# A two-layer trunk on one core: the first product of each layer from scaled residuals, and one addition moved ahead

## The chip, the cores and the metric

The kernel runs on one core of a Trainium2 chip. The engines are TensorE (PE, with PEld for its weight loads), VectorE (DVE), ScalarE (ACT), GpSimd (POOL) and SyncE (SP), which issues nearly all DMAs. The metric is the device time of one execution in microseconds (us), the median of the runs.

## What is computed

Two layers over 576 tokens (512 of a prompt, 64 of eight samples), width 1024, in float32. Each layer is a token mixer and a feed-forward part, each closed by a layer norm of a weighted sum with its input. Cut to what matters:

```python
z = x @ p['w_in']
u_pool, hq, hf, hi, hgate, cq, ckv, kpe, gates = jnp.split(z, _split_points(), axis=-1)
cq = rms_norm(cq, p['q_norm'])
q = (cq @ p['w_uq']).reshape(B, T, MLA_HEADS, MLA_NOPE + MLA_ROPE)
...
x = layer_norm(DN_ALPHA * x + m, p['ln1_g'], p['ln1_b'])
f, new_conv = conv_ffn(x, conv_buf, p['ffn_w_up'], p['ffn_conv_w'], p['ffn_conv_b'], p['ffn_w_down'])
x = layer_norm(DN_ALPHA * x + f, p['ln2_g'], p['ln2_b'])
```

The forget gates of the recurrent part (hf, turned into log f and log k) are built from the first query and gate products with logarithms and exponentials.

## The kernel before

Everything is kept transposed: x is `xT`, eight tiles of 128 channels by 576 tokens, and each product is a sum over the eight tiles in PSUM. Every engine has its own program, written out by hand, and the engines meet in semaphores; `Signal.at(l, n)` is the n-th event of layer l. A loop over the two layers (`Fori(0, DEPTH)`) stands on each engine.

The first pair of a layer is `cq` (two tiles of 128 output channels): `x_pair`, L963, 64 recorded matmuls of 288 columns. It goes tile by tile through `xT` and waits for each tile of x (`x_new`) and for its piece of the weights (`first_ready`). Behind it come the product for `ckv` (L942), that for `kpe` (L1564), and the quads `hf_quad` (L1224): two output tiles by seven products p1 to p7 instead of eight, in Strassen's manner, from sums of weights and differences of x that POOL makes (`hf_t`, `hf_s`), put together by DVE (`hf_outputs`, L2159, steps 1 to 7 of a quad, counted by `mg_taken`). Quads 0 and 1 are the gates, 2 and 3 the queries. `hf_t` lies in `own_lev` and `mreg`.

Between the quads DVE and ACT turn the gate sums into log f and log k: L2321, ACT Exp and Ln (L1857), L2326, the scalings L2333, L2337 and L2341, ACT Exp and Ln (L1862, L1864), L2350, a scan (L2355), then the rotary part of the queries and the copies of the keys (L2385, L2386), for which PE waits at L1607.

The end of a layer is `norm(l, 1)`: PE sums the residuals and their squares over the channels (L1536), ACT squares the mean (L1805), DVE makes the variance, ACT takes Ln and Exp (L1809, L1811), DVE subtracts the mean (L2265) and multiplies (L2280) tile by tile, ACT writes g times that plus b to `xT` (L1815). The next layer's pair reads those tiles.

The first product of the feed-forward part is already written differently: `up_classic` (L1550) reads residuals times g with two more columns, g and b, and DVE and ACT put the norm in behind the product.

At the program's start DVE and ACT compute the lower bounds of the gates (`lb_ready`, `lb_exp`, L2123 to L2135, ACT L1734). POOL starts with the differences of x.

Of the kernel before, what the change touches and what calls it, by code (L numbers as in the profile page):

```python
# [61 lines left out]
FIRST_PARTS = (0, 1, 2, 4, 8)  # L62
N_SCORES = 3
# [147 lines left out]
def build(nc, xT_in, w_stream, small_in, att_in, const_in, pages_in, kpe_in, page_table, pool_state,  # L211
          hgrn_state, conv_state, yT, ckv_out, kpe_out, pool_out, hgrn_p_out, hgrn_s_out, conv_out):
    with ExitStack() as ctx:
# [3 lines left out]
        def sem(name):  # L217
# [80 lines left out]
            [own_lev[:, i * HK * HALF:(i + 1) * HK * HALF] for i in range(3)] + [mreg[:, 6 * T:8 * T]])]  # L298
        lev_flat = [r1[:, 0:n_lev * SEQ], r1[:, n_lev * SEQ:2 * n_lev * SEQ], side[:, 4 * P + 2 * T:3 * HALF_DOWN],
# [235 lines left out]
        sq_ready = signal("sq_ready", 4)  # L535
# [83 lines left out]
        mean_sq_ready = signal("mean_sq_ready", 2)  # L619
        ln_mul = signal("ln_mul", 2 * KD)  # L620
        ln_centred = signal("ln_centred", 2 * KD)
        y_ready = signal("y_ready", 2 * KD)
# [103 lines left out]
        def _(sp):  # L726
# [77 lines left out]
            with sp.Fori(0, DEPTH) as l:  # L804
                sp.wait_ge(table_ready, 16)
                sp.wait_ge(*first_ready[2].at(l, 32))
                load_after(l, 1, LOAD)

# [5 lines left out]
                load(l, 2)  # L814
# [111 lines left out]
            for ready in first_ready:  # L926
                sp.wait_ge(*ready.at(DEPTH, 32))
# [3 lines left out]
        def _(pe):  # L931
            pe.sem_inc(layer_done.sem, 1)
            pe.wait_ge(ones_ready, 1)
            pe.sem_inc(x_new.sem, KD)
# [19 lines left out]
            def x_pair(l, tile, n, first, split=HALF):  # L954

                for k in range(KD):
                    if k in FIRST_PARTS:
                        pe.wait_ge(*first_ready[FIRST_PARTS.index(k)].at(l, 32))
                    pe.wait_ge(*x_new.at(l, first + k + 1))
                    for j in range(2):  # L960
                        w = w_slot[n % 2][:, (2 * k + j) * P:(2 * k + j + 1) * P]
                        for a, (lo, hi) in enumerate(((0, split), (split, T))):
                            mm = pe.matmul(slot(tile + j)[:, a * 512:a * 512 + hi - lo], w, xT[:, k, lo:hi],  # L963
                                           start=(k == 0), stop=(k == KD - 1))
# [262 lines left out]
            def hf_quad(l, p):  # L1227
# [6 lines left out]
                else:  # L1234
                    pe.wait_ge(*taken_at(l, TILE_CQ + 1))
# [12 lines left out]
                if p == 0:  # L1248
                    pe.wait_ge(*sq_ready.at(l, 4))
# [291 lines left out]
            def up_classic(l):  # L1541

                pe.wait_ge(*w_ready[0].at(l, 16 * (UP0 // 2 + 1)))
                for x in range(2):
                    for k in range(KD):
                        w = w_tile(UP0, x)[k]
                        if x == 0 and k in (0, KD - 1):
                            pe.wait_ge(*y_ready.at(l, 2 * (KD - 1 + k // (KD - 1))))
# [6 lines left out]
            with pe.Fori(0, DEPTH) as l:  # L1555

                x_pair(l, TILE_CQ, 0, 0)
                pe.wait_ge(*w_ready[1].at(l, 16))
                x_product(TILE_CKV, 1, 0).then_inc(tile_ready.sem, 1)
# [7 lines left out]
                for p in range(IN_PAIRS):  # L1567
                    hf_quad(l, p)
                    if p == 0:
                        pe.wait_ge(*sq_ready.at(l, 3))  # L1570
# [152 lines left out]
        def _(act):  # L1723
# [54 lines left out]

            def residual_copies(l, which):
                p1s, p5s = ((mg_p1s, mg_p5s), (up_p1s, up_p5s))[which]  # L1780
                for m in range(N_RES):
# [4 lines left out]
                    if m:  # L1786
                        residual_square(l, which, 2 * m - 1)
                        if which == 0:
                            scaled_residual(l, 2 * m - 1)
                    act.wait_ge(*summed_at(l, which, m, R_P5))  # L1790
# [4 lines left out]
                    if which == 0:  # L1795
# [3 lines left out]
                        scaled_residual(l, 2 * m)  # L1799
                residual_square(l, which, KD - 1)  # L1800

            def norm_scale(l, which):
# [3 lines left out]
                if which == 0:  # L1806
                    scaled_residual(l, KD - 1)
                act.wait_ge(*var_ready.at(l, which + 1))
                act.activation(rstd, rstd, ACT.Ln).then_inc(logs.sem, 1)  # L1809
                act.wait_ge(*logs.at(l, which + 1))  # L1810
                act.activation(rstd, rstd, ACT.Exp, scale=-0.5).then_inc(roots.sem, 1)  # L1811
# [298 lines left out]
        def _(dve):  # L2110
# [25 lines left out]
            dve.wait_ge(lb_ready, 5)  # L2136
            dve.wait_ge(const_ready, 16)
# [15 lines left out]
            def hf_outputs(l, p, first=1, last=7):  # L2153
# [13 lines left out]
                if last > 2:  # L2167
                    dve.wait_ge(*mg_summed.at(l, 7 * p + 5))
                    plus(c21, c12, hf_sum[p]["p7"])
                    dve.wait_ge(*mg_copied.at(l, 2 * p + 2))  # L2170
# [86 lines left out]
            def norm(l, which):  # L2257
# [4 lines left out]
                def centre(j):  # L2262
                    if which == 0:
                        dve.wait_ge(*y_ready.at(l, 2 * j + 2))
# [1068 lines left out]
```

## Time and profile before

| | |
|---|---|
| median of 3 runs | 2217.29 us |
| lowest and highest | 2217.11, 2218.4 us |
| the profiled execution's own time | 2217.46 us |
| its span, first to last instruction | 2215.7 us |
| PE busy | 98% |
| DVE, POOL, ACT busy | 55%, 48%, 24% |
| mean granted clock of PE | 0.995 |

The span is what the trace shows; the time of the execution is a little more. PE is busy nearly always, so the few places where it isn't decide about small changes. Layer 1 starts at about 1105 us in the trace.

### The profile page before, as it was taken

The numbers are of one execution on the slowest core, as the hardware profiler recorded it, in microseconds if no ns is written. First come the engines' busy times: TensorE is split into PE (matmuls) and PEld (weight loads), VectorE is DVE, ScalarE is ACT, GpSimd is POOL, SyncE is SP. The second block draws the span as 40 slices with busy tenths as digits, with TensorE's granted clock in tenths as the row PEclk, the third lists the DMA queues.
The fourth block names the chain that finished last, engine by engine and source line by source line (L and its number), as shares of the span: only waits on it lengthen the run. The fifth ranks groups of instructions, "written<-read, shape, count | busy, mean of one in ns | idle before, by whom it ended". The sixth has DMA issues, their size and how long they took to land.

```text
span 2215.7 us, 37254 instructions
## 1 busy us (share of the span) xinstructions
PE 2177.6 (98%) x11792; PEld 1676.7 (76%) x11792; DVE 1222.6 (55%) x2160; ACT 525.3 (24%) x1116; POOL 1068.3 (48%) x1188
## 2 busy tenths in 40 slices
PE   9999999999999999999899999999999999999996
PEld 6676787777777777777676767777777777777775
DVE  1844675333677666662238447743336776666523
ACT  2453353111141111100125533521111411110002
POOL 4121136576746666624241112456677376665251
PEclk9999999999999999999999999999999999999998
DMA  6222114222132222121132222132221322222211
GB/s 227 95 82 68 43 65 145 77 73 80 58 128 77 76 76 76 70 86 65 39 135 96 72 69 74 65 112 86 86 76 58 110 76 79 84 83 72 79 60 55
DMA packets 53058, 184.60 MB, mean 83 GB/s; under 512 B 7394, under 2 KB 28898, under 8 KB 39330
## 3 DMA queue, kind: packets, MB, share of 16 engines
q1 hardware_dynamic: 52608, 181.31, 23.6%
q8 instruction: 84, 1.38, 0.3%
q10 hardware_dynamic: 290, 1.29, 0.1%
q14 instruction: 76, 0.62, 0.1%
HBM read 173.39 MB, written 9.18 MB: 82 GB/s over the span
## 4 chain that ended last, share of the span: by engine, by line
PE 92%; DVE 4%; issue 3%; ACT 1%; DVEq 0%; DMA 0%; ACTq 0%; SPq 0%
PE ps L1342 26%; PE ps L1224 24%; PE ps L1384 17%; PE ps L942 5%; PE ps L1011 3%; PE ps L974 2%; PE ps L963 2%; PE ps L1550 1%; PE ps L1162 1%; PE ps L1414 1%; PE ps L995 1%; PE ps L1140 1%; PE ps L983 1%; PE ps L1063 1%; PE ps L1026 1%
## 5 line engine op out<-in xcount | busy, mean ns | idle before, releaser
L1342 PE MATMUL ps<-lq,mreg 128*128 128x288 f32 x1008 | 251.3, 406 | 0.0
L1342 PEld LDWEIGHTS ps<-lq,mreg 128*128 128x128 f32 x1008 | 191.5, 190 | 52.9
L1737 ACT ACTIVATE r<-ps 128x288 f32<-128x288 f32 (+7 forms) x264 | 112.8, 431 | 493.6 <-PE ps L1224 256.0
L1342 PE MATMUL ps<-xT,wring 128*128 128x288 f32 x672 | 169.8, 406 | 0.0
L1342 PEld LDWEIGHTS ps<-xT,wring 128*128 128x128 f32 x672 | 127.7, 190 | 35.3
L1224 PE MATMUL ps<-r,kbuf 128*128 128x288 f32 x576 | 143.6, 406 | 0.0
L2946 POOL TENSOR_TENSOR kbuf<-o_mla 128x288 f32<-128x288 f32 x42 | 33.3, 792 | 207.7 <-DVE o_mla L2720 207.7
L1224 PEld LDWEIGHTS ps<-r,kbuf 128*128 128x128 f32 x576 | 109.4, 190 | 30.2
L2073 ACT ACTIVATE r<-r 128x592 f32<-128x592 f32 x44 | 30.7, 697 | 428.2 <-DVE r L2756 428.2
L1224 PE MATMUL ps<-xT,wring 128*128 128x288 f32 x512 | 129.6, 406 | 0.0
L1737 ACT ACTIVATE o_mla<-ps 128x288 f32<-128x288 f32 (+1 forms) x108 | 45.1, 420 | 321.0 <-PE ps L1384 214.5
L1224 PEld LDWEIGHTS ps<-xT,wring 128*128 128x128 f32 x512 | 97.1, 190 | 27.6 <-issue 0.9
L2756 DVE SCALAR_TENSOR_TENSOR r<-r,small 128x592 f32<-128x592 f32 x88 | 106.3, 1208 | 12.4 <-DVE r L2753 12.0
L2753 DVE SCALAR_TENSOR_TENSOR r<-r,small 128x592 f32<-128x592 f32 x88 | 104.5, 1188 | 12.4 <-DVE r L2750 10.5
L942 PE MATMUL ps<-xT,wring 128*128 128x288 f32 (+2 forms) x384 | 93.8, 406 | 0.0
L1384 PE MATMUL ps<-r,side 128*128 128x288 f32 x372 | 92.7, 407 | 0.8 <-DVE r L2767 0.8
L1342 PE MATMUL ps<-xT,mreg 128*128 128x288 f32 x336 | 88.3, 406 | 0.0
L1342 PE MATMUL ps<-lq,wring 128*128 128x288 f32 x336 | 88.3, 406 | 0.0
L942 PEld LDWEIGHTS ps<-xT,wring 128*128 128x128 f32 x384 | 73.0, 190 | 20.3
L1224 PE MATMUL ps<-lq,r 128*128 128x288 f32 x336 | 87.3, 406 | 0.0
L1384 PEld LDWEIGHTS ps<-r,side 128*128 128x128 f32 x372 | 70.5, 190 | 21.0 <-issue 1.7
L2859 POOL TENSOR_TENSOR kbuf<-kbuf,xT 128x576 f32<-128x576 f32 x20 | 28.1, 1407 | 118.5 <-DVE xT L2218 118.5
(480 smaller groups left out, 4757.4 us busy)
## 6 DMA issues: line engine op xcount, KB each, us to landing
wring<-w_stream SPq DMA_DIRECT2D x98, 1024.0 KB, 4.9
side<-w_stream SPq DMA_DIRECT2D x18, 704.0 KB, 4.5
r<-pages_in SPq DMA_DIRECT2D x80, 128.0 KB, 2.1
vbuf<-w_stream SPq DMA_DIRECT2D x12, 512.0 KB, 3.7
r<-w_stream SPq DMA_DIRECT2D x12, 512.0 KB, 3.6
wring<-w_stream SPq DMA_DIRECT2D x8, 704.0 KB, 4.1
r<-w_stream SPq DMA_DIRECT2D x6, 704.0 KB, 4.1
mreg<-pages_in SPq DMA_DIRECT2D x32, 128.0 KB, 2.0
```

The lines of the kernel that those rows point to most:

```text
L942: mm = pe.matmul(out[0:w.shape[-1], a * 512:a * 512 + hi - lo], w, x[:, lo:hi], start=(k == 0), stop=(k == len(pairs) - 1))
L963: mm = pe.matmul(slot(tile + j)[:, a * 512:a * 512 + hi - lo], w, xT[:, k, lo:hi], start=(k == 0), stop=(k == KD - 1))
L974: pe.matmul(att_bank(n)[:, 0:keys], q96[:, j, e, t0:t0 + P], k96[:, j, e, 0:keys], start=True, stop=False)
L1011: mm = pe.matmul(value_bank[g:g + rows, part * 256:(part + 1) * 256], xT[:, k, m * P:m * P + rows], w_slot[part][:, k * 256:(k + 1) * 256] ...
L1224: mm = pe.matmul(banks[name], ws[:, k * P:(k + 1) * P], xs[:, k, :], start=(k == 0), stop=(k == n - 1))
L1342: mm = pe.matmul(up_sum[name], ws[:, k * P:(k + 1) * P], xs[:, k, :], start=(k == 0), stop=(k == HK - 1))
L1384: mm = pe.matmul(res_bank(which, m, i - 1), ws[:, k * P:(k + 1) * P], x, start=(k == 0), stop=(k == len(xs) - 1))
L1737: return act.activation(out, in_, func, **more)
L2073: act.activation(conv_h[u][0][:, 0:CX - 2], conv_h[u][0][:, 0:CX - 2], ACT.Silu).then_inc(silu_done.sem, 1)
L2753: dve.scalar_tensor_tensor(out=out, in0=src[:, 1:CX - 1], scalar=scalar(col + 2 * KF), in1=out, op0=ALU.mult, op1=ALU.add).then_inc(conv_s ...
L2756: dve.scalar_tensor_tensor(out=out, in0=src[:, 2:CX], scalar=scalar(col + 4 * KF), in1=out, op0=ALU.mult, op1=ALU.add).then_inc(conv_done. ...
L2946: pool.tensor_tensor(up_v[u], up_u2[u], up_p5s[u], ALU.add).then_inc(up_v_ready.sem, 1)
```

## The change

The first pair of a layer no longer reads x. At a layer's end ACT scales each residual by the norm's g and writes it to `y_next` (six tiles in `own_lev`, two in `vbuf`), with two more columns: g and b. The pair (`y_pair`) multiplies these, 290 columns in the second half instead of 288. Behind it, DVE computes mean * (W g) - (W g r) and multiplies by the kept 1/deviation, and ACT puts W b in with the sign turned, once as a square for the later norm and once as `cq`. The mean and 1/deviation of the second norm are kept in `r1` (`mean_kept`, `rstd_kept`). In layer 0 the input x is loaded to `y_next` with g and b columns of zero, a mean of 0 and a deviation of 1, and DVE copies it to `xT`.

POOL now waits for the pair's end before it writes `hf_t` (the pair's input lies in that buffer). SP issues the load of the third weights ahead of the small parameters. In the last norm the mean is copied, and four tiles are centred ahead of the root instead of five. The third step of quad 2 (`plus(c21, c12, p7)`) moves from behind DVE's three scalings to ahead of them.

```diff
 # sync
             for i in range(len(FIRST_PARTS) - 1):
                 lo, hi = FIRST_PARTS[i:i + 2]
-                sp.dma_start(xT[:, lo:hi, :], xT_in[:, lo:hi, :]).then_inc(first_ready[i].sem, 16)
+                own = min(hi, 6)
+                sp.dma_start(y_own[:, lo:own, 0:T], xT_in[:, lo:own, :]).then_inc(first_ready[i].sem, 16)
+                for k in range(own, hi):
+                    sp.dma_start(y_next[k][:, 0:T], xT_in[:, k, :]).then_inc(first_ready[i].sem, 16)
                 load_first(w_stream[0:1], i)
...
                 load_after(l, 1, LOAD)
+                load(l, 2)
                 sp.wait_ge(*layer_done.at(l, 5))
...
-                load(l, 2)
                 load_pages(l, 0)
 # tensor
+            def y_pair(l, tile, n, split=HALF):
                 for k in range(KD):
...
-                    pe.wait_ge(*x_new.at(l, first + k + 1))
+                    if k in (0, KD - 1):
+                        pe.wait_ge(*y_ready.at(l, KD - 2 + 2 * (k // (KD - 1))))
...
-                    pe.wait_ge(*taken_at(l, TILE_CQ + 1))
+                    pe.wait_ge(*ln_centred.at(l, 3))
...
-                x_pair(l, TILE_CQ, 0, 0)
+                y_pair(l, TILE_CQ, 0)
                 pe.wait_ge(*w_ready[1].at(l, 16))
+                pe.wait_ge(*x_new.at(l, KD))
                 x_product(TILE_CKV, 1, 0).then_inc(tile_ready.sem, 1)
 # scalar
+            def next_residual(l, j):
+                act.wait_ge(*residual_at(l, 1, j))
+                copy(y_next[j][:, 0:T], rT[:, j, :], scale=vec[:, V_LN2G + j:V_LN2G + j + 1]
+                     ).then_inc(y_ready.sem, 1 + (j == KD - 1))
...
                 residual_square(l, which, KD - 1)
+                if which == 1:
+                    next_residual(l, KD - 1)
...
+                    copy(two(mean_kept), two(ln_slot(0))[:, :, 0:HALF]).then_inc(mean_sq_ready.sem, 1)
...
-                    copy(two(sq_c[j]), halves(TILE_CQ + j), ACT.Square).then_inc(sq_ready.sem, 1)
-                    copy(two(cq[:, j, :]), halves(TILE_CQ + j)).then_inc(tile_act.sem, 1)
+                    copy(first_terms[j], slot(TILE_CQ + j)[:, 512 + HALF:512 + HALF + 2]).then_inc(sq_ready.sem, 1)
+                for j in range(2):
+                    act.wait_ge(*ln_centred.at(l, 4 + 2 * j))
+                    copy(sq_c[j], cq[:, j, :], ACT.Square, bias=first_terms[j][:, 1:2], scale=-1.0).then_inc(sq_ready.sem, 1)
+                    copy(cq[:, j, :], cq[:, j, :], ACT.Identity, bias=first_terms[j][:, 1:2], scale=-1.0
+                         ).then_inc(tile_act.sem, 1)
 # vector
             dve.wait_ge(lb_ready, 5)
+            for ap in (y_own[:, :, T:T + 2], y_next[6][:, T:T + 2]):
+                dve.memset(ap, 0.0)
+            dve.memset(y_next[7][:, T:T + 2], 0.0).then_inc(y_ready.sem, KD)
+            dve.memset(mean_kept, 0.0)
+            dve.memset(rstd_kept, 1.0).then_inc(ln_centred.sem, 1)
+            for i, count in enumerate(FIRST_COUNTS):
+                dve.wait_ge(*first_ready[i].at(0, count))
+                for k in range(FIRST_PARTS[i], FIRST_PARTS[i + 1]):
+                    dve.tensor_copy(xT[:, k, :], y_next[k][:, 0:T]).then_inc(x_new.sem, 1)
...
+                for j in range(2):
+                    dve.wait_ge(*sq_ready.at(l, j + 1))
+                    dve.scalar_tensor_tensor(out=two(cq[:, j, :]), in0=two(mean_kept), scalar=first_terms[j][:, 0:1],
+                                             in1=halves(TILE_CQ + j), op0=ALU.mult, op1=ALU.subtract
+                                             ).then_inc(ln_centred.sem, 1)
+                for j in range(2):
+                    dve.wait_ge(*ln_centred.at(l, 2 + j))
+                    dve.tensor_tensor(cq[:, j, :], cq[:, j, :], rstd_kept, ALU.mult).then_inc(ln_centred.sem, 1 + j)
...
+                hf_outputs(l, HF_PAIRS, first=3, last=3)
                 dve.wait_ge(*lb_log_ready.at(l, 1))
...
-                hf_outputs(l, HF_PAIRS, first=3)
+                hf_outputs(l, HF_PAIRS, first=4)
 # gpsimd
                 pool.wait_ge(*x_new.at(l, KD))
-                for ready in first_ready:
-                    pool.wait_ge(*ready.at(0, 32))
+                pool.wait_ge(*tile_ready.at(l, TILE_CQ + 2))
```

PE at the program's start, before: the first matmul of the pair (L963).

```order
L1555 ISA
L959 REGISTER_ALU [waits first_ready0]
L963 MATMUL ps<-xT,wring 128x288 [waits x_new]
L963 MATMUL ps<-xT,wring 128x288 x3
L959 REGISTER_ALU [waits first_ready1]
```

The same place after (the pair is L974 there).

```order
L1566 ISA
L970 ISA [waits first_ready0]
L974 MATMUL ps<-own_lev,wring 128x288 [waits y_ready]
L974 MATMUL ps<-own_lev,wring 128x290
L974 MATMUL ps<-own_lev,wring 128x288
```

The wait for x has become one for `y_ready`, at the first tile and at the last.

DVE at the program's start, after: the end of the lower-bound chain and what follows. Before, the branch into the loop stood right behind L2135, which is L2175 here.

```order
L2172 RECIPROCAL lb_tmp<-lb_tmp 128x4 [waits lb_ready]
L2174 TENSOR_TENSOR lb_all<-lb_tmp 128x4 [waits lb_ready]
L2175 MEMSET lb_all 128x4
L2178 MEMSET own_lev 128x6x2 [waits lb_ready]
L2178 MEMSET vbuf 128x2
L2179 MEMSET vbuf 128x2
L2180 MEMSET r 128x576
L2181 MEMSET r 128x576
L2185 COPY xT<-own_lev 128x576 [waits first_ready0]
```

L2179 is the memset that raises `y_ready`; it stands behind the chain.

DVE around the scalings of log k, before: L2326 is the operation ahead of them, L2159 an addition of a quad.

```order
L2326 SCALAR_TENSOR_TENSOR r<-lq,r 128x2304 [waits prep_act]
L2329 TENSOR_TENSOR lb_log<-lb_log,lb_tmp 128x4 [waits lb_log_ready]
L2330 REGISTER_ALU
L2333 TENSOR_SCALAR r<-r,lb_log1m 128x576 [waits prep_dve,chain_dve]
L2333 TENSOR_SCALAR r<-r,lb_log1m 128x576 x3
```

Still before, a few rows further on, at the last scaling.

```order
L2341 SCALAR_TENSOR_TENSOR r<-r,lb_log 128x576 [waits prep_dve]
L2341 SCALAR_TENSOR_TENSOR r<-r,lb_log 128x576 x3
L2168 REGISTER_ALU
L2159 TENSOR_TENSOR lq<-lq,ps 128x288 [waits mg_summed]
L2170 REGISTER_ALU
```

The same places after (the addition is L2208, the first scaling L2397).

```order
L2389 SCALAR_TENSOR_TENSOR r<-lq,r 128x2304 [waits prep_act]
L2217 REGISTER_ALU
L2208 TENSOR_TENSOR lq<-lq,ps 128x288 [waits mg_summed]
L2393 TENSOR_TENSOR lb_log<-lb_log,lb_tmp 128x4 [waits lb_log_ready]
L2394 REGISTER_ALU
L2397 TENSOR_SCALAR r<-r,lb_log1m 128x576 [waits prep_dve,chain_dve]
```

One addition has moved ahead of the scalings; the four behind it stay where they were.

## Rows read from the trace of the kernel before

**Rows 1.** The page: its head and the busy time of the engines.

```profile
span 2215.7 us, 37254 instructions
...
PE 2177.6 (98%) x11792; PEld 1676.7 (76%) x11792; DVE 1222.6 (55%) x2160; ACT 525.3 (24%) x1116; POOL 1068.3 (48%) x1188
```

**Rows 2.** Waits of PE: for whom, us in total, times, longest.

```profile
PE ps L963 <- ACT xT L1815: 6.4, 1, 6.4
PE ps L963 <- DMA wring<-w_stream: 4.2, 1, 4.2
```

**Rows 3.** Timeline, program start: start us, length us, engine, line.

```profile
4.23 18.73 PE L963 MATMUL ps<-xT,wring 128*128 128x288 f32 x64 [4.23 <-DMA wring<-w_stream]
...
10.61 0.21 ACT L1734 ACTIVATE lb_tmp<-lb_tmp 128x8 f32<-128x8 f32 x1
...
11.38 0.06 DVE L2135 MEMSET lb_all<- 128x4 f32 x1
...
22.79 7.92 PE L942 MATMUL ps<-xT,wring 128*128 128x288 f32 x32
```

**Rows 4.** Slices: PE, PEld, DVE, ACT, POOL busy, then the granted clock.

```profile
9.00:10.00 1.00, 1.00 (x3) 0.71 (x3) 0.00 (x0) 0.68 (x1) 0.00 (x0) 1.00 1.00 424
10.00:11.00 1.00, 1.00 (x5) 0.70 (x5) 0.14 (x1) 0.81 (x2) 0.00 (x0) 1.00 0.94 392
...
1102.00:1103.00 1.00, 0.00 (x0) 0.00 (x0) 1.00 (x3) 0.99 (x2) 0.00 (x0) 0.74 0.00 0
...
1109.00:1110.00 1.00, 1.00 (x5) 0.69 (x5) 1.00 (x2) 1.00 (x3) 0.00 (x0) 0.85 0.00 0
...
2201.00:2202.00 1.00, 0.00 (x0) 0.00 (x0) 1.00 (x3) 0.91 (x2) 0.00 (x0) 0.79 0.03 8
```

**Rows 5.** Timeline at the boundary of the layers.

```profile
1097.62 1.13 PE L1536 MATMUL ps<-kbuf,ones 128*128 128x288 f32 x4
...
1105.16 17.82 PE L963 MATMUL ps<-xT,wring 128*128 128x288 f32 x64 [6.41 <-ACT xT L1815]
...
1108.23 3.90 ACT L1815 ACTIVATE xT<-xT,small 128x576 f32<-128x576 f32 x5 [0.46 <-DVE xT L2280]
...
1122.82 7.92 PE L942 MATMUL ps<-xT,wring 128*128 128x288 f32 x32
```

**Rows 6.** PE's loop head at the boundary: line, operation, ns, start us.

```profile
L1555 PEldq COMPARE_BRANCH  x1: 3362/3362/3362, 1097.5 to 1097.5; - x1
...
L959 PEldq ALU_OP  x4: 32/32/36, 1101.0 to 1108.2; - x4
```

**Rows 7.** Timeline around log k and the first key copies, layer 0.

```profile
84.53 0.45 DVE L2159 TENSOR_TENSOR lq<-lq,ps 128x288 f32<-128x288 f32 x1
84.65 2.12 ACT L1862 ACTIVATE r<-r 128x2304 f32<-128x2304 f32 x1 [2.25 <-DVE r L2341]
...
85.03 4.15 PE L1224 MATMUL ps<-own_lev,vbuf 128*128 128x288 f32 x16 [0.50 <-DVE lq L2159]
...
88.08 2.12 ACT L1864 ACTIVATE r<-r 128x2304 f32<-128x2304 f32 x1
...
90.24 2.56 DVE L2350 TENSOR_TENSOR r<-r 128x2304 f32<-128x2304 f32 x1 [0.22 <-ACT r L1864]
...
114.00 0.66 PE L1607 MATMUL ps<-r 64*128 64x64 f32 x8 [0.37 <-DVE r L2386]
```

**Rows 8.** Timeline, POOL's differences and weight sums, and PE's p5.

```profile
13.52 2.62 POOL L2974 TENSOR_TENSOR own_lev<-xT 128x1152 f32<-128x1152 f32 x1 [13.06 <-DMA wring<-w_stream]
...
28.31 1.27 POOL L2987 TENSOR_TENSOR mreg<-wring 128x512 f32<-128x512 f32 x1 [4.31 <-DMA wring<-w_stream]
...
36.71 4.04 PE L1224 MATMUL ps<-own_lev,mreg 128*128 128x288 f32 x16
...
55.32 1.78 POOL L2990 TENSOR_TENSOR mreg<-wring 128x512 f32<-128x512 f32 x1
```

**Rows 9.** Timeline, ACT at the end of the last norm.

```profile
2208.46 3.90 ACT L1815 ACTIVATE xT<-xT,small 128x576 f32<-128x576 f32 x5 [0.46 <-DVE xT L2280]
```

More of the change, by code:

```diff
@@ L62 @@
 FIRST_PARTS = (0, 1, 2, 4, 8)
+FIRST_COUNTS = (32, 32, 32, 64)
+CQ_FIXES = 5
 N_SCORES = 3
@@ L298, in build @@
             [own_lev[:, i * HK * HALF:(i + 1) * HK * HALF] for i in range(3)] + [mreg[:, 6 * T:8 * T]])]
+        y_own = own_lev[:, 0:6 * (T + 2)].rearrange("p (k t) -> p k t", k=6)
+        y_at = 2 * KF * 34
+        y_next = [y_own[:, k, :] for k in range(6)] + [vbuf[:, 0:T + 2], vbuf[:, y_at:y_at + T + 2]]
+        assert T + 2 <= 2 * KF * 16 and y_at + T + 2 <= 5 * 512
+        mean_kept, rstd_kept = r1[:, 0:T], r1[:, T:2 * T]
         lev_flat = [r1[:, 0:n_lev * SEQ], r1[:, n_lev * SEQ:2 * n_lev * SEQ], side[:, 4 * P + 2 * T:3 * HALF_DOWN],
@@ L925, in _ @@
             sp.wait_ge(y_stored, 16 * (KD // 2))
-            for ready in first_ready:
-                sp.wait_ge(*ready.at(DEPTH, 32))
+            for ready, count in zip(first_ready, FIRST_COUNTS):
+                sp.wait_ge(*ready.at(DEPTH, count))
         @block.tensor
@@ L1810, in norm_scale @@
                 act.wait_ge(*logs.at(l, which + 1))
-                act.activation(rstd, rstd, ACT.Exp, scale=-0.5).then_inc(roots.sem, 1)
+                act.activation(two(rstd_kept) if which else rstd, rstd, ACT.Exp, scale=-0.5).then_inc(roots.sem, 1)
                 g, b = ((V_LN1G, V_LN1B), (V_LN2G, V_LN2B))[which]
@@ L2166, in hf_outputs @@
                     plus(c11, c11, hf_sum[p]["p2"])
-                if last > 2:
+                if first <= 3 <= last:
                     dve.wait_ge(*mg_summed.at(l, 7 * p + 5))
                     plus(c21, c12, hf_sum[p]["p7"])
+                if last > 3:
                     dve.wait_ge(*mg_copied.at(l, 2 * p + 2))
@@ L2262, in centre @@
                 def centre(j):
-                    if which == 0:
-                        dve.wait_ge(*y_ready.at(l, 2 * j + 2))
+                    dve.wait_ge(*y_ready.at(l, KD + 2 * j + 2 if which == 0 else 3 * KD + j + 1))
                     return dve.tensor_tensor(two(rT[:, j, :]), two(rT[:, j, :]), mean, ALU.subtract)
@@ L2274, in norm @@
                 dve.tensor_scalar(rstd, rstd, LN_EPS, None, ALU.max).then_inc(var_ready.sem, 1)
-                for j in range(1, HK + 1):
+                ahead = HK + 1 - which
+                if which:
+                    dve.wait_ge(*mean_sq_ready.at(l, 3))
+                for j in range(1 - which, ahead):
                     centre(j).then_inc(ln_centred.sem, 1)
@@ L2278, in norm @@
                 for j in range(KD):
-                    dve.wait_ge(*ln_centred.at(l, which * KD + j + 1))
-                    dve.tensor_tensor(two(rT[:, j, :]), two(rT[:, j, :]), rstd, ALU.mult).then_inc(ln_mul.sem, 1)
-                    if j + HK + 1 < KD:
-                        centre(j + HK + 1).then_inc(ln_centred.sem, 1)
-                        if j + HK + 2 == KD:
+                    dve.wait_ge(*ln_centred.at(l, 1 + CQ_FIXES + which * KD + j + 1))
+                    dve.tensor_tensor(two(rT[:, j, :]), two(rT[:, j, :]), two(rstd_kept) if which else rstd, ALU.mult
+                                      ).then_inc(ln_mul.sem, 1)
+                    if j + ahead < KD:
+                        centre(j + ahead).then_inc(ln_centred.sem, 1)
+                        if j + ahead + 1 == KD:
                             dve.sem_inc(tile_dve.sem, 1)
             with dve.Fori(0, DEPTH) as l:
+                dve.wait_ge(*ln_centred.at(l, 1))
+                for j in range(2):
[6 more added lines that the diff above has]
+                    dve.tensor_tensor(cq[:, j, :], cq[:, j, :], rstd_kept, ALU.mult).then_inc(ln_centred.sem, 1 + j)
                 dve.tensor_copy(lb_tmp[:, 8:12], lb_all[:, bass.ds(l * 4, 4)]).then_inc(chain_dve.sem, 1)
```

40 lines of the change are left out of this document (26 added, 14 removed).

## The prediction, made before the result was known

> **What bounds the kernel now.** I read the page first: TensorE (PE) is busy for 98% of a span of 2215.7 us [rows 1]. A change can save only where PE stands, and costs wherever it makes PE stand. The waits of PE, longest first, came next: 6.4 us ahead of L963 on ScalarE (ACT), once, and 4.2 us ahead of L963 on a DMA, once [rows 2]. Both are starts of the pair that the change rewrites: at the program's start and at the boundary of the two layers. The third reading was the timeline around both, to see who is last there; the fourth the granted clock in slices of 1 us; the fifth the timeline of VectorE (DVE) and ACT around log k, where the second part of the change lies.
>
> At the program's start the pair runs from 4.23 on and the next product, L942, starts at 22.79 [rows 3]. At the boundary PE's last sum starts at 1097.62 and ends at 1098.75, the pair starts at 1105.16, when ACT has written the first tile of the new x, and L942 starts at 1122.82 [rows 5]. The pair takes 18.56 us the first time and 17.66 the second.
>
> The clock explains both numbers. In 9:10 PE starts 3 matmuls of the pair, in 10:11 5, and in 1109:1110, where the granted clock averages 0.85, again 5 [rows 4]. [...] The record of the clock shows 1.00 from the start, but the count of matmuls in 9:10 is that of the slow level, and it rises in 10:11: taken at 10.2. So the first pair had 6.0 slow us and the second 4.1. Half of each is lost: 18.56 - 3.0 and 17.66 - 2.1 both leave 15.6 us for the pair at full clock.
>
> **The change, part by part.**
>
> *1. Program start.* Until now PE's pair waited for a tile of x and a piece of weights. Now its first matmul also waits for y_ready, which DVE raises in a memset that stands behind the lower-bound chain (wait lb_ready, the order of DVE shows it). That chain waits for ACT's Exp, which starts at 10.61, and its last memset starts at 11.38 [rows 3]. One wait for that memset and three tiny memsets follow; with 0.4 us for them PE starts at 11.8, not 4.23: 7.6 us later. Nothing hides this, PE has nothing else to do. The pair then needs 15.6 us and half of its slow stretch. With 6.0 slow us as before, L942 starts at 30.4 instead of 22.79 (+7.6); with 4.1, as at the boundary, at 29.5 (+6.7). I take +7.1. After L942's start the two layers repeat each other to 0.1 us (36.71 - 22.79 = 13.92 for p5 in one; the row of 1122.82 is 1100.03 behind that of 22.79 [rows 3, 5, 8]), so nothing further on in layer 0 waits for a fixed time, and the delay is kept whole.
>
> DVE also copies the eight tiles of x into xT there. Even at GpSimd's (POOL) 2.62 us for double the elements [rows 8], 1.31 each, they are done by 12 + 10.5 = 22.5, ahead of L942 at 29.5: nothing. Without that cover they would cost what they run over it.
>
> *2. Boundary.* The pair no longer waits for the norm, only for ACT's scaled copies of the residuals, the last of which stands right behind the last square; by then PE is in its last sums. What is late next is PE's own jump to the loop's head: its compare and branch starts at 1097.5 and takes 3362 ns, and the first instruction of the pair's loop head is seen at 1101.0 [rows 6]. Today that lies inside the wait for ACT; now it is exposed. So the pair starts at 1101.1, after a pause of 2.35 us, which is shorter than both pauses in which the clock fell: 3.7 us at the boundary and 2.6 at the end (0.79 in 2201:2202 puts that fall at 2201.6, PE's last matmul, the same L1536 one layer on, ends at 2199.0) [rows 4, 5]. I take it that the clock stays up. Then L942 could start at 1101.1 + 15.6 = 1116.7, and 1122.82 - 1116.7 = 6.1 us are saved. It also waits for the new x: ACT finishes that at 1108.23 + 3.90 = 1112.1 now [rows 5], and about half a us later after the change (below), so 4 us of cover are left.
> [...]
>
> *3. The norm behind the pair.* Per layer: two ACT copies of two columns; two DVE operations on 128x576 that read a kept mean and PSUM; two DVE products of two SBUF operands; two ACT squares and two ACT copies from SBUF, where before there were two and two from PSUM. DVE pays 0.45 for 128x288 of SBUF and PSUM [rows 7], so about 0.9 each. PE needs their banks for p1, 10 us after the pair (two products, L942 and L1564, lie between); DVE has freed them after 2. Covered by 8 us.
> POOL is the tight one. Its four differences hf_t lie in the buffer that now holds the pair's input, so they start behind the pair: 4 x 2.62 = 10.5, then the first weight sum, 1.27 [rows 8]: 11.8 us behind the pair's end, plus 0.1. PE wants both for p5 at 36.71, 13.9 after L942 starts [rows 3, 8]. The margin of 2.0 is lessened by DVE: where DVE's two-operand work met POOL's sums, one took 1.78 instead of 1.27 [rows 8], so two new products cost 1.0 to 1.4. Left: 0.6 to 1.0 us. Cost taken: nothing; bounds 0 and 1 us per layer, if POOL loses twice that.
> [...]
>
> *4. SP.* The load of the third weights moves ahead of small, att_w and the pages. It waits for the pair's end, and the others now queue behind it. POOL wants the third weights 10.6 us behind the pair and has them today 5.5 us behind L942's start (28.31, [rows 3, 8]); small and att_w are first read behind the first quad. Cost: nothing. Were they late, POOL's sums and with them p5 would be late by as much.
>
> *5. The third addition.* PE waits 0.50 us at 85.03 for the addition that DVE does at 84.53 [rows 7]. Moved ahead of the scalings, that wait is gone. But the addition now lies ahead of a chain that is closed from here to PE: DVE's scalings release ACT at 84.65, ACT's Exp and the Ln behind it end at 90.20, DVE starts on them at 90.24 after 0.22 idle and has no gap until it releases PE at 114.00, where PE waits 0.37 [rows 7]. The addition takes 0.48 with its pitch. Until now it ran while DVE waited for ACT anyway; moved, it pushes ACT and all that follows by 0.45 to 0.5. PE comes 0.5 earlier to 114.00 and finds DVE 0.45 later. So the layer gets 0.45 longer, not 0.5 shorter: +0.9 in two layers. Bounds: -1.0 (the idle is really gained) and +1.0.
>
> *6. The last norm.* At the end, ACT's copy of the mean and the kept rstd cost DVE the centring that it did while it waited: four tiles are centred ahead instead of five, so one more centring stands inside the row of products. ACT's last five tiles start at 2208.46 and take 3.90 [rows 9]; by my count of DVE's and ACT's instructions the last one ends 0.3 us later. At the boundary the same is covered (2).
>
> Sum: +7.1 - 6.1 + 0.9 + 0.3 = +2.2. The profiled execution took 2217.46 us (span 2215.7 and 1.8 around it), 0.2 above the median of 2217.29. Forecast: 2219.7.
>
> **The rivals.**
> *B, slower: the clock falls in the shorter pause.* The pause of 2.35 us is only 0.25 shorter than the one at the end, in which it fell. It stayed down from 1102.5 to 1109.3, 6.8 us [rows 4]. If the pair sees all of that it costs 3.4: +5.6, 2223.1; with the 4.1 of today, 2.1: +4.3, 2221.8. More than 4.4 slow us in the pair decide for slower by 0.2%. For it: the end's fall. Against: both falls came after pauses longer than this. Taken at 2222.5.
> *C: the idle at 85 is gained.* If the wait at 114 isn't bound by DVE, part 5 gives -1.0: sum +0.3, 2217.8. For it: the wait of 0.50 is real. Against: the 0.37 at 114.00 is real too, and DVE is without a gap ahead of it.
> *D: the clock at the start rises by itself, not by PE's work.* Then a start at 11.8 has no slow stretch at all: +4.6 instead of +7.1, sum -0.3, 2217.2. For it: before, it rose at 10.2, ahead of 11.8. Against: at the boundary it rose 4.1 us after PE resumed. [...]
> *E: POOL is late for p5* (or another new wait in the quads): up to 1 us per layer, 2220 to 2222.
> *F, faster: the pair doesn't wait for DVE at the start*, so that only the boundary's gain is left: -4.9 to -6.8, 2211 to 2213. Against it is the wait in the order of PE.
>
> **How the numbers follow.** Forecast A 0.53 (2218.5 to 2221), B 0.18, C 0.11, D 0.07, E 0.08, F 0.03. 0.2%, or 4.4 us, is about what a measurement of this kernel can tell from no change: between 2212.9 and 2221.7. Slower: most of B, a fifth of E and a small tail of A: 0.22. Faster: F and little else: 0.04. Same: 0.74. The range leaves out F below and the far end of B above: 2216.5 to 2223.0.
>
> **What the profile after would show.** Part 1: the pair's first matmul at 11.8, released by DVE, L942's counterpart at 29.4 to 30.5. Part 2: pause at the boundary 2.3 to 2.5 us with no wait for ACT's x, clock 1.00 through it, pair 15.6 us. Part 3: no PE idle ahead of p5. Part 5: no wait at the place of 85, and 1.2 to 1.4 us of waits for DVE, in sum, up to the place of 114. I am wrong if PE starts earlier than 11 us, if the clock's row at the boundary shows 0.50, or if the wait at 114 hasn't grown.

## The result, and the profile of the changed kernel

| | before | changed |
|---|---|---|
| median on the chip of this comparison, us | 2218.36 (17 runs, 2216.61 to 2220.11, and one of 5158.27) | 2223.26 (17 runs, 2219.54 to 2225.5) |
| ratio, 95% interval | | 1.0024, 1.0017 to 1.0031 |
| profiled execution: time, span, us | 2217.46, 2215.7 | 2224.26, 2222.5 |

The one run of 5158.27 us counts as slow, is not in the ratio, and moves the median by less than 0.1. By the ratio the change makes the kernel slower by 5.3 us (3.8 to 6.9); the medians differ by 4.9. The forecast was 2219.7 in a range from 2216.5 to 2223.0, so the time lies 3.6 above the forecast and 0.3 above the range.

The page's head answers to [rows 1]: PE is as busy as before, and the span is 6.8 longer.

```profile
span 2222.5 us, 37385 instructions
...
PE 2178.8 (98%) x11792; PEld 1676.7 (75%) x11792; DVE 1246.6 (56%) x2181; ACT 540.3 (24%) x1150; POOL 1069.6 (48%) x1188
```

PE's waits answer to [rows 2]. The 6.4 us for ACT are gone. In their place stand a wait for DVE's memset and one for "issue" (the engine waits for nothing that the profile shows), and a wait that the kernel before did not have stands at the end.

```profile
PE ps L974 <- DVE vbuf L2179: 13.1, 1, 13.1
PE ps L974 <- issue: 2.6, 1, 2.6
...
PE ps L951 <- DVE r L2430: 0.7, 2, 0.4
```

The start, against [rows 3]. The pair is at L974 now and the next product at L951.

```profile
10.37 0.40 ACTq L1743 DMA_DIRECT2D const<-const_in  x1
...
12.10 0.21 ACT L1746 ACTIVATE lb_tmp<-lb_tmp 128x8 f32<-128x8 f32 x1
...
12.86 0.06 DVE L2175 MEMSET lb_all<- 128x4 f32 x1
...
13.03 0.06 DVE L2179 MEMSET vbuf<- 128x2 f32 x1
...
13.14 1.33 PE L974 MATMUL ps<-own_lev,wring 128*128 128x288 f32 x2 [13.14 <-DVE vbuf L2179]
...
30.89 2.35 PE L951 MATMUL ps<-xT,wring 128*128 128x288 f32 x9
```

The pair begins 0.28 us behind the last memset of the lower-bound chain, 8.9 later than before, and the product behind it 8.1 later. The 0.8 between them is put down to the clock, by the count of matmuls: its record reads 1.00 in these slices of 1 us, but they show 3 matmuls in 15:16, as 1115:1116 does at 0.50 (below), 5 in 17:18 and 6 in 18:19. So the slow level is taken to have held for some 4.2 us of the pair, and for 6.0 before. That stretch differs from one execution to the next: it is 3.0 to 6.2 us over the nine profiles of this document in which the pair starts at 4.2 to 4.7.

The boundary, against [rows 5], and the clock there, against [rows 4].

```profile
1108.32 1.13 PE L1547 MATMUL ps<-kbuf,ones 128*128 128x288 f32 x4
...
1112.06 13.65 PE L974 MATMUL ps<-own_lev,wring 128*128 128x288 f32 x48 [2.61 <-issue]
...
1119.94 3.14 ACT L1851 ACTIVATE xT<-xT,small 128x576 f32<-128x576 f32 x4 [0.47 <-DVE xT L2333]
...
1129.43 2.83 PE L951 MATMUL ps<-xT,wring 128*128 128x288 f32 x11
```

```profile
1112.00:1113.00 1.00, 0.94 (x4) 0.79 (x5) 1.00 (x3) 1.00 (x1) 0.00 (x0) 1.00 0.06 16
...
1113.00:1114.00 1.00, 1.00 (x4) 0.71 (x3) 0.89 (x3) 0.68 (x2) 0.00 (x0) 0.50 0.00 0
...
1115.00:1116.00 1.00, 1.00 (x3) 0.70 (x3) 1.00 (x3) 0.53 (x2) 0.00 (x0) 0.50 0.00 0
1116.00:1117.00 1.00, 1.00 (x4) 0.71 (x3) 1.00 (x2) 0.80 (x1) 0.00 (x0) 0.79 0.00 0
```

PE stops at 1109.45 and goes on at 1112.06, a pause of 2.61. The granted clock stays at 1.00 through the pause and 0.9 us beyond it, then falls to 0.50 for 3.4 us (1.00 up to 1113, back at 1116.4, by the 0.79). So the fall is seen behind the pause, not in it, 3.6 us behind PE's last sum, and the pair takes 17.37 instead of 15.6. From PE's last sum to L951 it is 20.0 us now, and it was 24.1: the boundary gives 4.1.

GpSimd and p5, against [rows 8]:

```profile
31.14 2.62 POOL L3037 TENSOR_TENSOR own_lev<-xT 128x1152 f32<-128x1152 f32 x1 [30.68 <-PE ps L974]
33.84 3.02 POOL L3040 TENSOR_TENSOR own_lev<-xT,own_lev 128x1152 f32<-128x1152 f32 x1
36.83 3.15 POOL L3041 TENSOR_TENSOR own_lev<-xT 128x1152 f32<-128x1152 f32 x1
39.95 2.62 POOL L3044 TENSOR_TENSOR mreg<-xT,own_lev 128x1152 f32<-128x1152 f32 x1
42.54 1.26 POOL L3050 TENSOR_TENSOR mreg<-wring 128x512 f32<-128x512 f32 x1
...
44.80 1.38 PE L1235 MATMUL ps<-own_lev,mreg 128*128 128x288 f32 x5
```

The weight sum ends at 43.80, p5 starts at 44.80 without a wait, 13.91 behind L951 (13.92 before). POOL had 1.0 us to spare, and as much in the second layer.

Log k and the key copies, against [rows 7]:

```profile
94.78 2.18 PE L1235 MATMUL ps<-own_lev,vbuf 128*128 128x288 f32 x8 [0.21 <-DVE lq L2208]
...
115.73 2.38 PE L951 MATMUL ps<-mreg,r 128*128 128x512 f32 x8 [0.35 <-DVE r L2430]
...
122.56 0.66 PE L1619 MATMUL ps<-r 64*128 64x64 f32 x8 [0.37 <-DVE r L2450]
```

The wait of 0.50 has become 0.21 at a later step, a new one of 0.35 stands at 115.73, and the one that was at 114.00 is 0.37, as before. Matched one by one, PE's matmuls ran 8.08 us behind their twins of the kernel before at L951 and 8.56 behind at 115.73: the layer is 0.48 longer, and the second one 0.49.

The matched matmuls also close the account of the two profiled executions, which differ by 6.8 us: 8.1 at the start, 0.5 for the first layer's stretch up to 115.73, 0.4 for a longer stall of issue at L1151, 1.7 for a fall of the clock at 345 that the profile of before doesn't have (last section), 4.1 back at the boundary, 0.5 in the second layer, 0.5 back for a stall that only the kernel before has there, and 0.2 at the end. The fall at 345 is no part of the change.

### The profile page after: what moved, and what is told of

Its sections match the earlier page's. It is cut to its first block, busy times and chain, and to the rows that moved or that the text cites. A ratio compares the mean times of both kernels' runs of the same rounds, so it can differ in the third digit from the quotient of the medians.

```text
span 2222.5 us, 37385 instructions
## 1 busy us (share of the span) xinstructions
PE 2178.8 (98%) x11792; PEld 1676.7 (75%) x11792; DVE 1246.6 (56%) x2181; ACT 540.3 (24%) x1150; POOL 1069.6 (48%) x1188
## 4 chain that ended last, share of the span: by engine, by line
PE 93%; DVE 3%; issue 3%; ACT 1%; DMA 0%; DVEq 0%; SPq 0%; ACTq 0%
PE ps L1353 25%; PE ps L1235 24%; PE ps L1395 17%; PE ps L951 6%; PE ps L1022 3%; PE ps L985 2%; PE ps L974 2%; PE ps L1561 1%; PE ps L1173 1%; PE ps L1425 1%; PE ps L1006 1%; PE ps L1151 1%; PE ps L994 1%; PE ps L1547 1%; PE ps L1074 1%
## 5 line engine op out<-in xcount | busy, mean ns | idle before, releaser
L1749 ACT ACTIVATE r<-ps 128x288 f32<-128x288 f32 (+8 forms) x266 | 114.1, 433 | 492.4 <-PE ps L1235 255.7
L951 PE MATMUL ps<-xT,wring 128*128 128x288 f32 (+2 forms) x384 | 93.8, 406 | 0.0
L951 PEld LDWEIGHTS ps<-xT,wring 128*128 128x128 f32 x384 | 73.0, 190 | 20.3
L2814 DVE TENSOR_SCALAR r<-r,small 128x592 f32<-128x592 f32 x88 | 72.9, 828 | 22.4 <-DVE r L2810 13.3
```

The costliest lines, as they stand in the source:

```text
L951: mm = pe.matmul(out[0:w.shape[-1], a * 512:a * 512 + hi - lo], w, x[:, lo:hi], start=(k == 0), stop=(k == len(pairs) - 1))
L1749: return act.activation(out, in_, func, **more)
L2814: dve.tensor_scalar(out, src[:, 0:CX - 2], scalar(col), scalar(V_CB + x * KF + u), ALU.mult, ALU.add).then_inc(conv_step.sem, 1)
```

## The experiments

Each kernel was timed in five rounds beside the kernel before on its chip; the times of before there were 2218.1 (first four), 2218.05 (next four) and 2218.17 (last two). Each kernel has 11 runs but the second of "Both" (6), the first with the loop written out (5) and the last, with all edits (5). The medians of two kernels are known to each other within about 2 us, so the profile has to carry what is smaller.

**The zero columns first.** The memsets move from behind the lower-bound chain to the start of DVE's program:

```
             dve.memset(rms_eps[:, :], RMS_EPS)
+            for ap in (y_own[:, :, T:T + 2], y_next[6][:, T:T + 2]):
+                dve.memset(ap, 0.0)
+            dve.memset(y_next[7][:, T:T + 2], 0.0).then_inc(y_ready.sem, KD)
...
             dve.wait_ge(lb_ready, 5)
-            for ap in (y_own[:, :, T:T + 2], y_next[6][:, T:T + 2]):
-                dve.memset(ap, 0.0)
-            dve.memset(y_next[7][:, T:T + 2], 0.0).then_inc(y_ready.sem, KD)
```

> The changed kernel, with the one edit that VectorE writes the zero columns of the pair's input (and raises y_ready) as its first work, ahead of the lower-bound chain. Theory (the chain of ScalarE's Exp and VectorE's memsets is all that holds the pair at the start): the pair starts at 4.3 instead of 13.14, has some 6 slow us ahead of the clock's rise instead of 4.2, so it runs 0.9 longer, and the program is 8.0 us shorter than the changed kernel: 2215.2, that is 3 us below the kernel before. Rival 1 (the smaller packets of x, which land 1 us or more later, hold the pair as well once it starts early): the pair starts at 5 to 6 and waits for a DMA inside; 6 to 7 us shorter, 2216 to 2217. Rival 2 (the start isn't on the path, the loss lies at the clock and the additions): within 1 us of the changed kernel, 2222 to 2224.

Measured: 2215.13, ratio 0.9989 (0.9980 to 0.9998), 8.1 below the changed kernel. The timeline of its start:

```profile
0.94 0.06 DVE L2155 MEMSET vbuf<- 128x2 f32 x1
...
4.27 1.32 PE L974 MATMUL ps<-own_lev,wring 128*128 128x288 f32 x2 [4.27 <-DMA wring<-w_stream]
...
22.99 1.38 PE L951 MATMUL ps<-xT,wring 128*128 128x288 f32 x5
```

The pair starts with its first weights again, and L951 0.2 us from where it was in the kernel before. All of the loss at the start is the place of three memsets of 0.06 us, and in this run nothing waits for the packets of x. (With the pause filled as well, below, PE once waited 0.45 for a piece of the weights inside this pair.) With the start alone repaired the change is a small gain, 3.0 us.

This profile has the boundary as well, with a shorter pause:

```profile
1101.74 3.78 PE L974 MATMUL ps<-own_lev,wring 128*128 128x288 f32 x9 [2.42 <-issue]
```

```profile
1103.00:1104.00 1.00, 1.00 (x4) 0.71 (x3) 0.90 (x2) 0.55 (x1) 0.00 (x0) 0.50 0.00 0
```

A pause of 2.42 brought the clock down too, for 3.4 us, and the pair took 17.38.

**The addition, back and alone.** The third addition of the first quad is put back behind the scalings in the changed kernel, and moved alone in the kernel before:

```
-                hf_outputs(l, HF_PAIRS, first=3, last=3)
                 dve.wait_ge(*lb_log_ready.at(l, 1))
...
-                hf_outputs(l, HF_PAIRS, first=4)
+                hf_outputs(l, HF_PAIRS, first=3)
```

> The changed kernel, with the third addition of the first quad put back behind the scalings of log k. Theory (the addition lengthens the closed chain of VectorE and ScalarE up to the first matmul of the attention in each layer): 0.9 us shorter than the changed kernel, 2222.3, with the wait of 0.5 back at the place of 85 and the offset against the kernel before no longer growing from there to 114. Rival (the idle at 85 is really gained): 1.0 us longer, 2224.3.

> The kernel before, with the move of the third addition alone. Theory: 0.9 us longer than the kernel before, 0.45 in each layer: the wait of 0.50 at 85.03 goes, the one at 114.00 grows from 0.37 to 1.3. Rival: 1.0 us shorter, the wait at 114.00 unchanged.

Measured: 2222.92 with the addition back (ratio 1.0019, 1.0010 to 1.0028), and 2219.76 for the move alone (1.0008, 0.9998 to 1.0017). The signs are those of the theory, the sizes are below what medians tell apart. The profile of the move alone shows where the cost arises, but not as I had expected it: the wait at 114 didn't grow, there is a new one one product earlier.

```profile
77.47 0.44 DVE L2159 TENSOR_TENSOR lq<-lq,ps 128x288 f32<-128x288 f32 x1
...
78.02 1.81 DVE L2335 TENSOR_SCALAR r<-r,lb_log1m 128x576 f32<-128x576 f32 x4
...
90.33 2.56 DVE L2352 TENSOR_TENSOR r<-r 128x2304 f32<-128x2304 f32 x1 [0.71 <-ACT r L1864]
...
107.26 1.99 PE L942 MATMUL ps<-mreg,r 128*128 128x512 f32 x4 [0.35 <-DVE r L2368]
```

DVE's idle time ahead of L2352 is 0.71, and it was 0.22 [rows 7]: the addition has left the time in which DVE waits for ACT, and stands in the chain ahead of ACT. With two pairs of kernels further down there are four pairs that differ by this move alone; their medians differ by 0.3, 1.7, 1.9 and 1.0 us, all in one direction, 1.2 in the mean. The matmuls of the four pairs of profiles, matched one by one from the start of a layer to the place of 107, give 0.2 to 0.5 us a layer, 0.7 in two layers in the mean.

The run with the addition back also shows the changed kernel's start in another execution:

```profile
11.64 0.06 DVE L2175 MEMSET lb_all<- 128x4 f32 x1
...
11.93 0.85 PE L974 MATMUL ps<-own_lev,wring 128*128 128x288 f32 x1 [11.93 <-DVE vbuf L2179]
...
30.18 1.13 PE L951 MATMUL ps<-xT,wring 128*128 128x288 f32 x4
```

11.93, where the first profile had 13.14. What moved is ACT's Exp (12.10 there, 10.88 here), which lies behind a third piece of weights and the issue of the constants (at 10.37 there and 9.15 here, 0.40 long in both). The three profiles with the late memsets have L951 at 30.89, 30.18 and (next experiment) 30.43: 7.4 to 8.1 behind 22.79, in the mean 7.7.

**Four more operations at the same place.** To amplify the addition's term, four reductions stand ahead of the moved addition (kernel before, in each layer; their results aren't used):

```
+                    for i in range(4 if p == HF_PAIRS else 0):
+                        dve.tensor_reduce(extra[:, i:i + 1], hf_sum[p]["p7"], AX_X, ALU.max)
                     plus(c21, c12, hf_sum[p]["p7"])
```

> The kernel before, with the third addition ahead of the scalings, and ahead of it, at the same place, four more operations of VectorE in each layer, without use: reductions of 128x288 in PSUM to one column, some 0.4 us each. It amplifies the term of the addition. Theory (the chain of VectorE and ScalarE from the scalings to the first products behind the quads is closed): 4 x 0.4 = 1.6 us per layer more than with the move alone, which took 2219.8: 2223. Rival (the chain has slack of a microsecond or more): 2220.

Measured: 2221.28, ratio 1.0016 (1.0007 to 1.0025), 1.5 above the move alone, where 3.2 was expected: the medians lie halfway between theory and rival and settle nothing. The profile does:

```profile
77.89 1.54 DVE L2171 TENSOR_REDUCE extra<-ps 128x1 f32<-128x288 f32 x4
...
88.05 2.18 PE L1225 MATMUL ps<-own_lev,vbuf 128*128 128x288 f32 x8 [1.49 <-DVE lq L2160]
...
109.14 2.04 PE L943 MATMUL ps<-mreg,r 128*128 128x512 f32 x5 [0.35 <-DVE r L2371]
```

The reductions take 1.54 in all, and PE's product is at 109.14 instead of 107.26. Of these 1.9, 0.3 was there before the reductions (the matmuls ran that much later from the first pair on), so 1.5 us of work at this place made the layer 1.6 longer; in the second layer the matched matmuls show a step of 1.4. PE pays it at 88.05, where it waits 1.49 for the additions behind the scalings, and the wait at 109.14 stays 0.35: DVE's chain is late by the same amount there. So the chain from the scalings to PE has no slack.

**The pause filled.** Five matmuls without use run ahead of PE's jump:

```
                     norm_sum(l, 1, x, 1)
+                for i in range(5):
+                    pe.matmul(bank[3][:, 0:HALF], ones[:, :], sin[:, 0:HALF], start=True, stop=True)
                 pe.sem_inc(layer_done.sem, 1)
```

> The changed kernel, with five matmuls without use (128x288, into a bank that is free) behind TensorE's last sums and ahead of its jump to the loop's head, so that some 0.6 us of the pause behind them are busy and the pause is that much shorter; the jump itself takes as long as before. Theory (the clock falls at the boundary because TensorE stands still for 2.6 us, and the pair pays half of the 3.4 slow us behind it): if the jump is processed while the five are still running, the pause falls to 2.0 and the clock stays at 1.00 in the boundary's slices; 1.7 us shorter than the changed kernel, 2221.6. If the clock falls all the same, 0 to 0.6 longer. Rival (the fall has nothing to do with the pause): the clock falls at the same place and the time is 0 to 0.6 longer.

Measured: 2221.62, ratio 1.0016 (1.0007 to 1.0025), 1.6 below the changed kernel. The timeline and the clock:

```profile
1106.93 2.59 PE L1732 MATMUL ps<-const,ones 128*128 128x288 f32 x10
1109.74 0.51 PE L974 MATMUL ps<-own_lev,wring 128*128 128x288 f32 x1 [0.23 <-issue]
```

```profile
1110.00:1111.00 1.00, 1.00 (x5) 0.79 (x5) 1.00 (x3) 0.99 (x2) 0.00 (x0) 1.00 0.07 16
...
1112.00:1113.00 1.00, 1.00 (x5) 0.75 (x4) 1.00 (x3) 0.76 (x1) 0.00 (x0) 1.00 0.00 0
```

The five stand as ten in the record and took 2.59, not 0.6, so they filled nearly the whole pause; the jump went on beside them (its compare and branch starts at 1105.9 and takes 3.58). The pair starts 2.65 behind the last useful sum, as late as without them. The clock stays at 1.00, and the pair takes 15.70 (L951 is at 1125.44). Useful sum to L951 is 18.35 instead of 19.98: the clock's part of the boundary is 1.6, and at this place it hangs on PE standing still. In the three profiles with the pause (2.61, 2.50 and 2.42 us) the clock fell, and in the five in which it is filled or gone it didn't.

**Both.** The two edits together, without and with the addition back:

> The changed kernel with two of the edits together: the zero columns first on VectorE (8.1 us shorter alone) and the five matmuls without use ahead of TensorE's jump (1.6 us shorter alone, in ten passes that took 2.59 us and left 0.23 us of pause, so that the clock stayed up). Theory (two separate losses, at the start and at the boundary, that add): 2213.4, 4.7 us below the kernel before, with the clock at 1.00 through the boundary. Rival (the second layer waits for something else once the pair ends earlier, ScalarE's new x or GpSimd's differences): the pair's end moves but the next product or p5 waits; 2215.

> The same two edits, and the third addition put back behind the scalings of log k. Theory (the move costs 0.45 in each layer): 0.9 us below the kernel with the two edits alone, 2212.5. Rival (the move costs nothing, or gains): equal to it or up to 1.0 us above.

Measured: 2213.67, ratio 0.9980 (0.9971 to 0.9989), and 2211.78, ratio 0.9970 (0.9958 to 0.9983). The losses at the start and at the boundary add, and nothing in the second layer waits in their place. In the profile of the first of the two the clock had fallen once more, at 1431 (below), which may be part of the 1.9 between them.

**The jump taken away.** PE's loop over the layers is written out; the other engines keep theirs. The columns stay first:

```
-            with pe.Fori(0, DEPTH) as l:
+            for l in range(DEPTH):
```

> The changed kernel with the zero columns first, and TensorE's loop over the two layers written out, so that at the boundary it has no compare and branch (the other engines keep theirs). Theory (the 2.4 us of pause ahead of the second pair are TensorE's own jump): the pause is under 0.5 us, the clock stays up, the pair takes 15.7; 2.1 + 1.7 = 3.8 us below the kernel with the columns first: 2211.3. Rival 1 (another wait is right behind the jump: ScalarE's last scaled residual, or the weights): the pause stays at 1 to 2.4 us, with a releaser other than issue; 2213 to 2215. Rival 2 (the longer program is fetched in pieces that cost TensorE as much elsewhere): waits for issue in the second layer, 2213 to 2216.

Measured: 2208.92, ratio 0.9960 (0.9947 to 0.9974), 6.2 below the kernel with the columns first alone. Its boundary:

```profile
1097.41 0.65 PE L1547 MATMUL ps<-kbuf,ones 128*128 128x288 f32 x2
1097.90 11.86 PE L974 MATMUL ps<-own_lev,wring 128*128 128x288 f32 x48
...
1113.49 7.92 PE L951 MATMUL ps<-xT,wring 128*128 128x288 f32 x32
...
1127.84 2.45 PE L1235 MATMUL ps<-own_lev,mreg 128*128 128x288 f32 x9 [0.27 <-POOL mreg L3050]
```

The pause is gone with the branch, ACT's last scaled residual was in time, and the pair takes 15.6 us. Now POOL is late for p5, by 0.27: its first difference starts at 1115.11, 1.6 behind the pair's end. What holds it is its own jump: ACT's last tile of x is there at 1111.7, POOL's branch stands right behind it, and its next instruction comes 3.0 us later.

```profile
L3033 POOLq COMPARE_BRANCH  x1: 50/50/50, 1111.8 to 1111.8; - x1
L3033 POOLq FUSED_REGOPS  x1: 55/55/55, 1114.8 to 1114.8; - x1
```

POOL's loop was not written out, so what that would give is not shown. The time is 2.4 better than I had expected, which needs a control.

**The control, and all together.** The kernel before with PE's loop written out and nothing else; and the changed kernel with columns first, loop written out and addition back:

> The kernel before, with TensorE's loop over the layers written out and nothing else: the control for the unrolled runs. Theory (before the change the jump lies inside the wait for ScalarE's new x, so that it costs nothing): the wait ahead of the second pair stays at 6.4 us with the same releaser, and the time is that of the kernel before, 2218, at most 0.8 less, since a stall for issue of some 0.8 us near the start of the attention was gone in the other unrolled kernel. Rival (the unrolled program itself is faster, through fewer stalls for issue all over, and the gain of 6.2 that it gave with the change was partly this): 2214 to 2216.

> The changed kernel with three edits: the zero columns first, TensorE's loop over the layers written out, and the third addition put back behind the scalings. Theory (the three losses add: 8 us at the start, 6 at the boundary with its clock, 0.4 for the addition in each layer): 0.8 below the kernel with the first two, which took 2208.9, so 2208.1, 10 us below the kernel before. Rival (without the pause GpSimd is late for p5, where the kernel with two edits waited 0.3 us for it, and takes the addition's gain back): 2209 to 2210.

Measured: the control 2215.97, ratio 0.9990 (0.9981 to 0.9999), 2.2 below the kernel before; its wait ahead of the second pair is 6.50, for ACT, as expected. So the loop written out is worth some 2 us without the change, and the expectation for it (at most 0.8) was too low. In its profile 0.6 of that is an earlier rise of the clock in the first pair, and the rest comes in steps of some 0.3 us, at 120 and 281 in the first layer and at 1220 in the second, none of them at the jump; I didn't find their cause. Of the 6.2 above, 4.0 are left for the pause and the clock (3.8 expected); matched one by one, the matmuls show a step of 4.4 there. All together take 2207.97, ratio 0.9953 (0.9940 to 0.9967): 10.2 us below the kernel before, 15.3 below the change as it was made, and 8.0 below the control. It is the fastest of all.

## Why the prediction was wrong

Worked out again with what the runs showed, the sum is +7.7 (start) - 4.1 (boundary) + 0.9 (addition) + 0.2 (tail) = +4.7. From 2218.36 it gives 2223.1, and 2223.26 was measured. That they meet to 0.2 is in part luck: the start alone varies by 0.7 between profiles, the addition is 0.7 by the pairs that differ in it alone, and a fall of the clock of 1.7 is in some executions and not in others.

- **1, program start: mechanism right, size small by 0.6.** PE waits for DVE's memset, as said. 11.8 was predicted and 11.93, 12.2 and 13.14 were seen; L951 was taken 7.1 later and was 7.4 to 8.1 later. The chain's end depends on when a piece of weights lands, and the slow stretch of the clock changes too (4.2 to 5.2 us in these three profiles, 3.0 to 6.2 where the pair starts early); I took the one execution that I had as fixed. Rival D (the clock rises by itself) is out: it rose 4.2 us behind the pair's start at 13.14. Rival F is out too.
- **2, boundary: here the prediction failed.** The starting figures stand by [rows 4, 5]: before, the granted clock went from 1.00 to 0.50 in 1102:1103 (0.74, so at 1102.5, 3.7 us behind the end of PE's last sum) and back in 1109:1110 (0.85, so at 1109.3). That leaves 4.1 slow us for the pair from 1105.16 on, and half of them, 2.1, is what its 17.66 has above 15.6. One of the slices between:

```profile
1108.00:1109.00 1.00, 1.00 (x3) 0.70 (x3) 1.00 (x3) 0.77 (x1) 0.00 (x0) 0.50 0.00 0
```

  The step that failed is "I take it that the clock stays up". The pause was 2.61, 0.26 longer than the 2.35 worked out from the branch, and the clock fell. I had before me a fall 2.6 us behind PE's last work and a pause that I put at 2.35, and took a quarter of a microsecond as enough, from a duration of one branch in one execution. The quarter wasn't the point: with the columns first the pause was 2.42, 0.07 over my figure, and the clock fell as well. I had compared the length of a pause with the time from PE's last work to the fall, as if PE's return held the clock up. Here it didn't: in the three profiles with this pause the fall came 2.6, 3.4 and 3.6 us behind PE's last sum, each time when PE was at work again. It cost 1.7, with 0.3 more for the longer pause (0.16 of that is the branch, 3.52 us here and 3.36 in the kernel before). Rival B named this with 0.18, but priced it from the slow stretch of before (6.8 us, all or 4.1 of it in the pair) at 2.1 to 3.4; it was 3.4 us of slow clock, and half of that. So B's mechanism came, with a size below the one I gave it. That the jump is the pause, and that its 2.4 to 2.6 us were newly exposed, was right and is shown by the loop written out.
What the branch spends its time on (3.33 to 3.58 us in five profiles) no run here shows.
- **3, the norm behind the pair: right.** No PE idle ahead of p5, POOL's margin 1.0 (0.6 to 1.0 predicted). Rival E appears only when the pause is gone, with 0.27, and by POOL's own jump, which I hadn't counted.
- **4, SP: right,** no new wait for small, the weights or the pages.
- **5, the addition: size right or a little high, place wrong.** +0.48 in the first layer of this comparison, where 0.45 was predicted, and 0.2 to 0.5 in the pairs that differ by the move alone; rival C is out. The new waits for DVE up to the place of 114 are 1.0 us in sum, where I had given 1.2 to 1.4. But I wrote that I would be wrong if the wait at 114 hadn't grown, and it is 0.37 as before. The delay had been paid at 115.73 (107 in the kernel before), where PE waits for an earlier product of the same DVE chain; after that PE and DVE are late by the same amount and the old wait doesn't change.
- **6, the last norm:** ACT's last tile ends 0.2 us further behind PE's last sum than before (13.6 for 13.4), where 0.3 was predicted.
- **The base.** The sum was made against 2217.46 and the kernel before had a median of 2218.36 in this comparison, 0.9 more. With the 0.6 of the start and the 2.0 of the boundary (-4.1 for -6.1) this makes 3.5 of the 3.6 between forecast and result. Any one of the three right, the others as they were, would have kept the time in the range.

## What to carry to other kernels

When work is pulled into a wait, ask what the engine's own sequencer does in it: a loop's jump that was hidden for nothing can become the next thing that is late (here a branch of 3.5 us, 2.6 of it newly exposed), and the clock can fall behind such a pause (to 0.50 for 3.4 us in the three profiles with a pause of 2.4 to 2.6 us). A signal that an engine raises by a trivial instruction belongs ahead of every wait of that engine; here three memsets of 0.06 us behind a chain cost 8 us, as much as the repaired change gains against its control. Once one engine's jump is gone, the next engine's may be what is late (POOL's 3.0 us here, with p5 late by 0.27). And work that looks idle to PE may sit in a wait of the engine that does it: before moving it, look at where that engine is waited for next (here the wait of 0.50 went, and 0.35 came at 107).

## What the hardware showed that I had not expected

- **The clock falls at a second place, in some executions only.** In the profile of the changed kernel it is at 0.50 in 345:346 as well, in the middle of PE's work:

```profile
344.00:345.00 1.00, 1.00 (x9) 0.92 (x8) 0.89 (x4) 0.00 (x0) 1.00 (x2) 1.00 0.97 410
345.00:346.00 1.00, 1.00 (x4) 0.71 (x4) 1.00 (x5) 0.91 (x2) 1.00 (x1) 0.50 0.08 33
```

  PE had waited 0.79 for DVE at 342.2 and then done small matmuls. The same fall, some 314 us behind L951's start of its layer, is in 5 of the 12 profiles, of variants of both kernels (the changed one, 345; addition back, 1440; addition alone, 1437; four reductions, 338; columns first and pause filled, 1431), and costs 1.7 us where it is (3.4 us at 0.50). It can explain part of the spread of 3 to 6 us between runs of one kernel: of the changed kernel's 17 runs the 9 with a mean granted clock of 0.995 have a median of 2224.26 us, the 7 with 0.996 one of 2223.06, and the one with 0.997 took 2219.54. What decides it is open.
- **The slow stretch comes in two lengths.** Between the first pair and PE's last work the 12 profiles have twelve stretches at 0.50: eight of 3.4 us (at 345, behind the pauses of 2.4 to 2.6 us, and the like) and four of 6.8, which are those behind the pauses of 6.4 to 6.5 [rows 4, 5].
- **Each matmul without use of 128x288 is two in the record,** 0.52 us together: five were ten. The 0.6 that I had put for the five was an estimate, 0.12 for each, that no run shows.
- **A program without a loop isn't only without its jump:** the control gained 2.2 us with the jump hidden, 1.7 by its profile.
